# Expert passes of 64 rows: one stationary operand of 64 columns in place of two of 32

## The edit

In passes of 64 rows (A and B), one matmul with 64 stationary columns writes 64 PSUM partitions, in place of two with 32 columns each. Passes of 32 rows (X) keep four matmuls of 32 columns. Nothing else is different.

```diff
@@ unit_sums (gate and up)
                         rows = PASS_ROWS[c]
-                        groups, parts32 = P // rows, rows // 32
-                        for q in range(4):
-                            g, at32 = q // parts32, r + 32 * (q % parts32)
+                        groups = P // rows
+                        for g in range(groups):
                             at = COL[n] * (groups * b + g)
-                            mm = pe.matmul(ps[32 * q:32 * q + 32, bank, 0:COL[n]], hX[:, i, at32:at32 + 32],
+                            mm = pe.matmul(ps[rows * g:rows * g + rows, bank, 0:COL[n]], hX[:, i, r:r + rows],
                                            raw[buffer][:, at:at + COL[n]], start=(i == 0), stop=(i == KD - 1),
                                            skip_group_check=True)
@@ down_sums
-                            for quarter in range(4):
-                                g, half = quarter // (rows // 32), quarter % (rows // 32)
-                                mm = pe.matmul(ps[32 * quarter:32 * quarter + 32, bank, col:col + w],
-                                               stationary[:, 32 * half:32 * half + 32],
+                            for g in range(P // rows):
+                                mm = pe.matmul(ps[rows * g:rows * g + rows, bank, col:col + w], stationary,
                                                raw[buffer][:, D * j + w * g:D * j + w * g + w],
```

## The program it belongs to

```python
D_MODEL, SEQ, D_FF, N_EXPERTS, TOP_K = 1024, 256, 3584, 8, 2

def swiglu(h, w_gate, w_up, w_down):
    return (jax.nn.silu(h @ w_gate) * (h @ w_up)) @ w_down

def moe_swiglu(h, router_w, w_gate, w_up, w_down):
    logits = jnp.dot(xt, router_w, preferred_element_type=jnp.float32)
    top_val, top_idx = lax.top_k(logits, TOP_K)
    top_w = jax.nn.softmax(top_val, axis=-1)
    ...                    # rows sorted by expert, in chunks of one expert each
    ys = lax.map(expert_block, (xs, chunk_e))    # swiglu(xc, w_gate[e], w_up[e], w_down[e])
    out = jnp.zeros((N, D)).at[buf_tok].add(ys * buf_w[:, None], mode='drop')
```

## Baseline

| | before |
|---|---|
| median of three runs | 1368.5 us (1367.85 to 1369.38) |
| profiled execution, its own time / its span | 1368.58 us / 1366.8 us |
| PE busy, share of the span | 1296.5 us, 95% |
| PE weight loads (PEld) | 704.0 us, 52% |
| DVE / ACT busy | 452.3 us / 290.5 us |
| mean granted TensorE clock | 0.984 |
| HBM traffic | 477.32 MB read, 350 GB/s over the span |
| gate and up sums (L2572) | 4864 records, 478.2 us |
| down sums (L2615), passes A and B / X | 1568 records, 181.1 us / 1120 records, 73.5 us |

### Profiler output for the unedited kernel

The page is one execution under the profiler, slowest core; times in us unless marked ns, Lnnn a source line. Parts: engine busy times, 40 slices in busy tenths (PEclk is TensorE's granted clock), DMA queues, the critical chain, the costliest instruction groups (busy, mean ns, idle before and its releaser), DMA issues.

```text
span 1366.8 us, 24966 instructions
## 1 busy us (share of the span) xinstructions
PE 1296.5 (95%) x10994; PEld 704.0 (52%) x10995; DVE 452.3 (33%) x808; ACT 290.5 (21%) x520; POOL 32.8 (2%) x82
## 2 busy tenths in 40 slices
PE   5999999999999989997689999999999999899997
PEld 4766888787888676431233333443343333243342
DVE  4876867777459665200100120001101110000011
ACT  2346544343433462110010000010010000010000
POOL 1101100000001010000000000000000000000000
PEclk9999999999999999998889999999999999899999
DMA  9989748888436758999999999999999999999996
GB/s 336 322 339 330 233 175 312 309 299 307 177 124 209 306 198 316 377 418 419 417 420 418 420 419 417 407 407 420 418 419 420 420 420 418 418 417 420 418 419 252
DMA packets 101695, 482.13 MB, mean 353 GB/s; under 512 B 9768, under 2 KB 11888, under 8 KB 67792
## 3 DMA queue, kind: packets, MB, share of 16 engines
q1 hardware_dynamic: 97632, 475.06, 86.9%
q10 hardware_dynamic: 2720, 2.93, 0.8%
q0 software_dynamic: 1232, 2.50, 0.7%
HBM read 477.32 MB, written 1.05 MB: 350 GB/s over the span
## 4 chain that ended last, share of the span: by engine, by line
PE 82%; DMA 8%; DVE 4%; ACT 2%; SPq 2%; issue 1%; POOL 0%; DVEq 0%; ACTq 0%
PE ps L2572 32%; PE ps L2615 15%; PE ps L2256 8%; PE ps L2258 8%; PE ps L2257 8%; DMA raw<-in_moe_w_down_dram 5%; DMA weights<-in_ada_w_dram 2%; DMA raw<-in_moe_w_up_dram 2%; PE ps L2631 1%; SPq L850 1%; PE ps L2589 1%; DVE weights_lo L1328 1%; PE ps L2546 1%; PE ps L2337 1%; PE ps L2178 1%
## 5 line engine op out<-in xcount | busy, mean ns | idle before, releaser
L2572 PE MATMUL ps<-raw,hX 128*32 128x512 f32 (+1 forms) x4864 | 478.2, 546 | 19.2 <-DMA raw<-in_moe_w_up_dram 14.3
L2572 PEld LDWEIGHTS ps<-raw,hX 128*32 128x32 f32 x4864 | 153.9, 110 | 316.5 <-issue 274.3
L2615 PE MATMUL ps<-raw,m_actT 128*32 128x512 f32 x1568 | 181.1, 606 | 1.7 <-DMA raw<-in_moe_w_down_dram 1.7
L2256 PE MATMUL ps<-weights_hi,hT_hi 128*128 128x512 f32 (+1 forms) x416 | 162.2, 390 | 2.6 <-DVE hT_lo L1434 1.4
L1749 DVE TENSOR_TENSOR m_act<-m_act,ps 128x512 f32<-128x512 f32 (+1 forms) x28 | 17.4, 621 | 432.7 <-PE ps L2572 431.9
L2258 PE MATMUL ps<-weights_hi,hT_lo 128*128 128x512 f32 (+1 forms) x416 | 159.1, 383 | 0.0
L2257 PE MATMUL ps<-weights_lo,hT_hi 128*128 128x512 f32 (+1 forms) x416 | 158.7, 382 | 0.0
L1328 DVE TENSOR_TENSOR weights_lo<-weights,weights_hi 128x2048 fp32r<-128x2048 f32 (+1 forms) x52 | 113.2, 2203 | 2.3 <-ACT weights_hi L1010 1.1
L2615 PEld LDWEIGHTS ps<-raw,m_actT 128*32 128x32 f32 x1568 | 51.6, 112 | 112.6 <-issue 100.8
L1010 ACT ACTIVATE weights_hi<-weights 128x2048 fp32r<-128x2048 f32 (+1 forms) x48 | 87.2, 1841 | 56.0 <-PE ps L2258 51.4
L2256 PEld LDWEIGHTS ps<-weights_hi,hT_hi 128*128 128x128 f32 x416 | 78.3, 188 | 20.9 <-issue 4.8
(11 more groups left out here) (281 smaller groups left out, 1074.9 us busy)
## 6 DMA issues: line engine op xcount, KB each, us to landing
raw<-in_moe_w_down_dram SPq DMA_DIRECT2D x96, 1024.0 KB, 22.3
raw<-in_moe_w_gate_dram SPq DMA_DIRECT2D x64, 1024.0 KB, 16.9
raw<-in_moe_w_up_dram SPq DMA_DIRECT2D x64, 1024.0 KB, 23.0
raw<-in_moe_w_gate_dram SPq DMA_DIRECT2D x64, 768.0 KB, 21.6
raw<-in_moe_w_up_dram SPq DMA_DIRECT2D x64, 768.0 KB, 21.8
weights<-in_ada_w_dram SPq DMA_DIRECT2D x19, 2048.0 KB, 10.0
raw<-in_moe_w_down_dram SPq DMA_DIRECT2D x32, 512.0 KB, 20.8
weights<-in_ffn_w_gate_dram SPq DMA_DIRECT2D x14, 1024.0 KB, 5.2
```

The source lines that it names most:

```text
L2256: pe.matmul(dst, stat_hi, hi, start=start, stop=False, skip_group_check=True)
L2572: mm = pe.matmul(ps[32 * q:32 * q + 32, bank, 0:COL[n]], hX[:, i, at32:at32 + 32], raw[buffer][:, at:at + COL[n]], start=(i == 0), stop=(i ...
L2615: mm = pe.matmul(ps[32 * quarter:32 * quarter + 32, bank, col:col + w], stationary[:, 32 * half:32 * half + 32], raw[buffer][:, D * j + w ...
```

## Measured

The kernel now needs 1.2% more time.

The changed kernel takes 1386.4 us (median of 4 runs, 1385.43 to 1388.3) against 1368.6 us (four runs) for the kernel before: ratio 1.0124, 95% interval 1.0112 to 1.0135, or 17.8 us slower. The profiled execution took 1387.01 us, its span is 1385.2 us (before 1366.8 us).

A forecast was written before the change was run, and what follows sets the result against it. TensorE was taken to set the pace from about 750 us on, with weight transfers close behind. 192 x 0.165 = 32 us, less up to 4.8 us of absorbed waits, gave 27 us more: 1395 us, 80% range 1372 to 1410.

The forecast's parts named there:

- Step 1: Passes of 64 rows: two 64-column tiles stream a group in 0.32 us, as four 32-column tiles did.
- fewer instructions bring next to nothing: Passes of 64 rows: half the instructions and weight loads go away, but the loads are hidden already.
- Step 2: Slots 2 and 4: each of 192 array-shape changes costs about 0.165 us, range 0.08 to 0.22, together 32 us.
- Step 3: Expert stage from about 750 us: TensorE's weight waits, 3.6 + 1.2 us, absorb at most 4.8 us of added time.

## Review

### Why the prediction was right, and what was mis-sized

The forecast was 1395 us, 26.5 us slower, from one mechanism: streaming stays the same, and 192 changes between 64- and 32-column tiles are added in slots 2 and 4. The measured time is 1386.4 us, 17.8 us slower. Direction and main mechanism held; two terms of the sum were off, and in the same direction. The time was inside the range.

**The main cause: changes of tile width.** In the two slots whose weight chunks are multiplied with passes of 64 and of 32 rows in turn (slots 2 and 4), TensorE has to go from one tile width to the other and back in every chunk. With 64-column tiles kept everywhere else but taken out of those two slots, the kernel took 1368.0 us, 0.9984 of before. With all matmuls as in the change but their order turned so that 130 of the 197 changes of width in its trace were left, it took 1376.0 us instead of 1386.4.

**Step 1, that streaming would not change: right.** The prediction read 0.3225 us for four records of 384 elements out of two lines of the chain, and took two tiles of 64 columns to need the same. The up sums of slot 6, which has no pass of 32 rows, took 27.62 us with 64-column tiles against 27.47 us with 32-column ones, with half the records, and the 0.15 us between them is one change of width just ahead of them. It was also right that fewer instructions bring next to nothing: the kernel with 64-column tiles outside slots 2 and 4 alone was 0.04 to 0.28% faster.

**Step 2, the price of a change, 0.165 us: too high.** It was taken from changes between 32-column and full-width tiles near the end of the kernel before, which had no change between 64 and 32 columns. Eight chunks with 16 changes became 2.31 us longer (25.80 to 28.11 us, 15.48 to 17.79 us, and two more pairs), 0.144 us each. Over 192 changes this is 27.7 us and not 31.7. TensorE was indeed 27.6 us late at 1177.65 us, when all of them were behind it.

**Step 3, what a later TensorE gains back, "less at most those 4.8 us": the step that failed.** The prediction listed TensorE's waits for weights after 750 us, 3.6 + 1.2 us, and took their sum as all that a later TensorE could gain back. What came back was 9.7 us: one and the same stretch of work, from where the second half of slot 5 (one pass of 32 rows) begins to where that of slot 6 does, took 48.6 us before (1150.07 to 1198.66) and 38.9 us after. The waits, 4.8 us, are half of it. Most of the rest is the clock: after waits of about 1 us each from 1172 us on, the granted clock of the kernel before fell from 1.00 to 0.50 (2.4 to 1.2 GHz), eight records took 1.51 us in place of 0.85, twice, and the down sums behind them 16.72 in place of 13.9 us, 4.1 us in all; 0.8 us is not put down to anything. In the changed kernel TensorE reaches this place later than the weights, never waits, and keeps a granted clock of 1.00. That the clock goes with the waits is seen in all six kernels: in the three that wait there it fell (windows of 5 us at 0.50, 0.53 and 0.66 at the lowest), in the three that don't it stayed at 1.00.

With both sizes as measured the sum is 27.7 - 9.7 = 18.0 us, against 17.8 measured. The two errors, 4.0 and 4.9 us, are 8.9 us; the forecast, rounded to 1395, was 8.6 us too high.

**How much of the added time reaches the end depends on where it stands.** With mixed widths in slot 2 alone the kernel took 1377.9 us, in slot 4 alone 1373.1 us, beside 1369.4 us before on the same chip: 8.5 and 3.6 us, for about the same 13.8 us of added TensorE time each. Beside the kernel with no mixed chunks (1368.0 us) it is 9.9 and 5.0 us. The prediction had no such difference. In slot 2 TensorE is already a full ring of 18 buffers behind (the transfers fall from 416 to 369 GB/s between 880 and 890 us in the kernel before), so the transfers stop with it (4.34 MB less moved by 1200 us with slot 2 alone mixed, 10.4 us at 419 GB/s; 1.30 MB or 3.1 us with slot 4 alone), and the waits in slot 5 stay: with slot 2 alone mixed, three of them were left, and the work behind the last one started 9.8 us later than with no mixed chunks. In slot 4 most of the added time only takes TensorE from being early to being late; with slot 4 alone mixed no wait was left, and the stretch that follows took 38.9 us in place of 47.0. That the two single effects sum to 12.1 us (14.9 beside the kernel with no mixed chunks) and not to 17.8 is in keeping with this: the recovery in slot 5, 9.7 us in all, can be had once. Slot 4 alone already uses up all of it, slot 2 alone a part, and both together no more than all. A forecast of the split made before these two runs was about 12 and 5 us; both lie just above the intervals (4.9 to 11.4 and 0.8 to 4.5 us over before). That the place matters is shown; its size is known no closer than these intervals.

Not settled is what the 0.144 us consist of. By an estimate from the trace's own periods, the first weight loads of the new width come about 0.1 us after the old width has stopped streaming; how much is the load and how much the emptying of the array was not measured apart.

### What to carry to other kernels

Halving the number of matmul instructions was worth next to nothing here, where weight loads are hidden and all column tiles are at work (1368.0 against 1369.4 us), and it cost 17.8 us once neighbouring matmuls needed different tile widths: count the changes of tile shape in the order in which TensorE gets them, and price each from the chain of waits. If both widths are wanted, group them: turning the order in every second chunk gave back 10.4 of the 17.8 us. When you put a bound on what a later engine can gain back from its waits, add what the granted clock fell by after them.

### What the runs showed of the hardware that was not expected

- Three waits of 1.0 to 1.2 us with 0.85 us of matmuls between them led up to the fall of the granted clock from 1.00 to 0.50 in the kernel before; it came back only in the window from 1185 us on, with TensorE busy without a gap. Waits and clock cost 9.7 us together, of which at most 4.8 us are the waits. A kernel with more work on TensorE ran this stretch faster.
- The price of a change between 64- and 32-column tiles did not depend on the amount of work around it: 2.31 us for 16 changes with five units of 384 columns, five of 512, three of 384 and three of 512.
